# A DiT block on eight cores: the fourth late adaLN block is summed by VectorE, tables load early, and key rotation changes engines

## The chip, the cores and the metric

The kernel runs as one program on the 8 cores of a Trainium2 chip. Each core computes 64 of the 512 latent tokens and reads all weights from memory itself; there is no exchange between cores. The metric is the device time of the slowest core in microseconds (us), as the median of three runs.

## What is computed

One transformer layer in float32. The reference, cut to what matters here:

```python
mod   = silu(c)     @ w_ada + b_ada        # (6*2048): sh1, sc1, gt1, sh2, sc2, gt2
mod_c = silu(c_ctx) @ w_ada + b_ada
h  = rms_norm(x,  g_mix_pre) * (1 + sc1)  + sh1          # 512 latent tokens
hc = rms_norm(xc, g_mix_pre) * (1 + csc1) + csh1         # 256 context tokens
p  = h @ w_in;   pc = hc @ w_in[:, :KV_COLS]
# group A: keys and queries rms-normalised, rotated; attention over latent + context keys
# group B: keys and queries rotated; window of 128 plus context keys, one sink logit per head
# group C: gated depthwise convolution of width 3
y  = concat([oa, ob, oc]) @ w_out
x  = x + gt1 * rms_norm(y, g_mix_post)
h2 = rms_norm(x, g_ffn_pre) * (1 + sc2) + sh2
x  = x + gt2 * rms_norm((silu(h2 @ w_gate) * (h2 @ w_up)) @ w_down, g_ffn_post)
```

The model width is 2048 (16 chunks of 128 rows, KC), the FFN width 5632. The context stream's own update is not needed at this depth.

## The kernel before, in words

**Weights come as one stream.** SyncE (SP) walks a fixed list of loads, STREAM, nearly all of 1 MiB (128 x 2048 float32; those of the queries and of group C are 0.75 MiB), and puts each into one of up to 20 staging slots of 8 KiB per partition. A load is either a *unit* (kind "w"), used by TensorE (PE), or an *ada block row* (kind "a", `a0` to `a47`), used by VectorE (DVE). Which slot a load takes, and which earlier load must have been used before, is worked out ahead by `rings()` from `SLOT_LIVES`, a list of slots with the stretch of the stream in which each may be used: the slot that was taken longest ago is next. Slots share memory with other tiles, so some are only there for a while. SP issues in the order of the list, so one load that waits for its slot holds back all behind it.

**The units, in order.** U_0 to U_31: the columns of `w_ada` for sh1 and sc1, multiplied on PE. U_KV+0 to +3: the keys and values of group B, four chunks of `w_in` each, for the context tokens and the window. U_A+0 to +3: the keys and values of group A, for all 768 tokens. U_Q+0 to +15: the queries. U_C+0 to +15: group C, and between its units the attention (scores, softmax, values of six head tiles). U_O: `w_out`. U_P: the columns of `w_ada` for gt2, multiplied on PE with `silb`, silu(c) spread over 64 columns. U_G: gate and up. U_D: down.

**The ada rows** belong to the other late blocks (ADA_BLOCKS, before: sh2, sc2, gt1). VectorE adds each row block, times its silu(c) value, to an accumulator `acc` or `acc_first` of 128 x 2048; PE sums the 128 partitions later, for sh2 and sc2 as columns (`ada_columns`), for gt1 as a row beside the output projection (`g_row`). ADA_BEFORE says how many ada loads stand ahead of which unit.

**The keys.** Once the units of A are done, ScalarE (ACT) and VectorE copy them from PSUM to `rawA` (those of B to `rawB`). ACT squares A's keys, VectorE sums and finds the roots, ACT scales. GpSimd (POOL) rotates B's keys, then applies the gain to and rotates A's keys, from tables (`cosK`, `sinK`, `kgain`, `mask` and others) that ACT's queue loads behind its copies of `rawA`. PE turns the keys (`turn_keys`) between two units of the queries, given by PE_KEYS: B behind U_Q+5, A behind U_Q+13.

**Behind the output projection** stands a chain: squares, sum, root, x1, squares, sum, root, `diag`, turning, h2, without which U_G cannot start. PE runs U_P's units between its steps.

## Time and profile before

| | us |
|---|---|
| median of 3 runs | 953.38 |
| lowest, highest | 951.91, 958.78 |
| the profiled execution, as a run | 960.5 |
| its span (core 6, the slowest) | 958.7 |
| spans of the other cores | 935.3 (core 4) to 953.5 (core 3) |
| PE busy in the span | 693.2 (72%) |
| VectorE, ACT, GpSimd busy | 172.5, 100.5, 28.3 |
| DMA share from 240 to 300 us, over the eight cores | 0.61 to 0.68 |
| moved by DMA | 300.38 MB, mean 313 GB/s |

A stretch's row gives how long each engine was busy in it, the clock that PE was granted (1.00 is 2.4 GHz, 0.50 is 1.2 GHz, means in between), the mean busy share of the core's 16 DMA engines and what they moved. The chain is followed back from the last instruction, at each step to what released it. Of an instruction the timeline gives start and duration.

### The profile page before, as it was taken

The numbers are of one execution on the slowest core, as the hardware profiler recorded it, in microseconds if no ns is written. First come the engines' busy times: TensorE is split into PE (matmuls) and PEld (weight loads), VectorE is DVE, ScalarE is ACT, GpSimd is POOL, SyncE is SP. The second block draws the span as 40 slices with busy tenths as digits, with TensorE's granted clock in tenths as the row PEclk, the third lists the DMA queues.
The fourth block names the chain that finished last, engine by engine and source line by source line (L and its number), as shares of the span: only waits on it lengthen the run. The fifth ranks groups of instructions, "written<-read, shape, count | busy, mean of one in ns | idle before, by whom it ended". The sixth has DMA issues, their size and how long they took to land.

```text
span 958.7 us, 6521 instructions; the slowest of 8 cores (935.3 to 958.7 us)
## 1 busy us (share of the span) xinstructions
PE 693.2 (72%) x2809; PEld 244.9 (26%) x2809; DVE 172.5 (18%) x194; ACT 100.5 (10%) x161; POOL 28.3 (3%) x39
## 2 busy tenths in 40 slices
PE   2568579999999642999986666666666666666655
PEld 0123023333454221435332111121111222111111
DVE  0012035557444440132121100000000000000001
ACT  2441052000000110223110000000000010000000
POOL 2000001000000005100000000000000000000000
PEclk9987568878878765789999999999999999999998
DMA  8999999999686898897999999999999999999995
GB/s 258 332 340 344 330 327 296 335 323 326 213 259 203 265 307 291 267 342 282 262 346 346 340 334 337 346 345 327 345 343 343 331 334 339 340 339 337 341 338 181
DMA packets 49580, 300.38 MB, mean 313 GB/s; under 512 B 5476, under 2 KB 7440, under 8 KB 20624
## 3 DMA queue, kind: packets, MB, share of 16 engines
q1 hardware_dynamic: 46624, 296.37, 92.4%
q10 hardware_dynamic: 2288, 2.52, 1.2%
q0 software_dynamic: 640, 1.07, 0.5%
q8 instruction: 22, 0.36, 0.1%
q14 instruction: 6, 0.05, 0.0%
HBM read 299.43 MB, written 0.52 MB: 313 GB/s over the span
## 4 chain that ended last, share of the span: by engine, by line
DMA 61%; PE 33%; SPq 2%; ACT 1%; ACTq 1%; DVE 1%; POOL 1%; issue 0%; DVEq 0%
DMA stage<-in_w_up 19%; PE PS L1020 18%; DMA stage<-in_w_ada 14%; DMA stage<-in_w_down 14%; DMA stage<-in_w_gate 10%; PE PS L968 6%; DMA mask<-in_mask 4%; PE PS L1061 3%; PE PS L1138 1%; SPq L393 1%; PE PS L1025 1%; PE PS L1036 1%; PE PS L998 1%; ACTq L555 1%; PE PS L1106 1%; PE PS L1077 0%
## 5 line engine op out<-in xcount | busy, mean ns | idle before, releaser
L968 PE MATMUL PS<-stage,h 128*64 128x512 f32 (+1 forms) x768 | 173.6, 574 | 94.3 <-DMA stage<-in_w_gate 48.7
L1020 PE MATMUL PS<-stage,xT 128*128 128x512 f32 x320 | 173.3, 712 | 3.7 <-ACT xT L542 2.1
L968 PE MATMUL PS<-stage,hid 128*64 128x512 f32 x352 | 88.4, 624 | 47.0 <-DMA stage<-in_w_down 46.9
L968 PEld LDWEIGHTS PS<-stage,h 128*64 128x64 f32 x768 | 47.8, 137 | 217.4 <-DMA stage<-in_w_gate 80.3
L1020 PEld LDWEIGHTS PS<-stage,xT 128*128 128x128 f32 x320 | 71.8, 227 | 103.8 <-issue 100.6
L998 PE MATMUL PS<-stage,silp 128*32 128x512 f32 x256 | 53.8, 928 | 50.9 <-DMA stage<-in_w_ada 50.9
L734 DVE SCALAR_TENSOR_TENSOR acc<-stage,sil,acc 128x2048 f32<-128x2048 f32 x30 | 70.9, 2363 | 45.6 <-DMA stage<-in_w_ada 44.7
L968 PEld LDWEIGHTS PS<-stage,hid 128*64 128x64 f32 x352 | 22.0, 139 | 112.6 <-DMA stage<-in_w_down 81.4
L934 DVE COPY both<-PS 128x1024 f32<-128x1024 f32 (+1 forms) x3 | 3.4, 1134 | 255.7 <-PE PS L968 255.7
L968 PE MATMUL PS<-stage,own 128*64 128x384 f32 x128 | 30.7, 637 | 19.4 <-DMA stage<-in_w_in 18.7
L968 PE MATMUL PS<-stage,silb 128*64 128x512 f32 x128 | 30.9, 604 | 14.3 <-DMA stage<-in_w_ada 14.3
L734 DVE SCALAR_TENSOR_TENSOR acc_first<-stage,sil,acc_first 128x2048 f32<-128x2048 f32 x15 | 35.3, 2351 | 14.3 <-DMA stage<-in_w_ada 13.6
L1061 PE MATMUL PS<-stage,own 128*32 128x512 f32 (+1 forms) x256 | 33.7, 668 | 0.0
L488 ACT ACTIVATE both<-PS 128x1024 f32<-128x1024 f32 (+1 forms) x3 | 2.9, 952 | 256.4 <-PE PS L968 256.4
L968 PE MATMUL PS<-stage,oT 128*64 128x512 f32 x128 | 28.1, 594 | 0.0
L998 PEld LDWEIGHTS PS<-stage,silp 128*32 128x32 f32 x256 | 6.0, 130 | 83.2 <-DMA stage<-in_w_ada 73.2
L903 DVE TENSOR_TENSOR yg<-PS,grow 128x512 f32<-128x512 f32 x4 | 2.6, 686 | 137.0 <-ACT fjunk L653 127.4
L968 PEld LDWEIGHTS PS<-stage,own 128*64 128x64 f32 x128 | 10.6, 171 | 35.1 <-DMA stage<-in_w_in 21.2
L653 ACT ACTIVATE fjunk<-PS 128x512 f32<-128x512 f32 x2 | 1.2, 592 | 166.6 <-PE PS L968 166.6
L981 PEld LDWEIGHTS PS<-ident,xtok 128*128 128x128 f32 x96 | 14.2, 179 | 14.3 <-issue 12.5
L981 PE MATMUL PS<-ident,xtok 128*128 128x128 f32 x96 | 17.8, 345 | 0.0
L763 DVE COPY xT<-PS 128x512 f32<-128x512 f32 x12 | 8.3, 691 | 49.8 <-PE PS L981 49.8
(166 smaller groups left out, 328.9 us busy)
## 6 DMA issues: line engine op xcount, KB each, us to landing
stage<-in_w_ada SPq DMA_DIRECT2D x96, 1024.0 KB, 26.5
stage<-in_w_down SPq DMA_DIRECT2D x44, 1024.0 KB, 33.3
stage<-in_w_gate SPq DMA_DIRECT2D x32, 1024.0 KB, 33.8
stage<-in_w_up SPq DMA_DIRECT2D x32, 1024.0 KB, 33.3
stage<-in_w_in SPq DMA_DIRECT2D x32, 768.0 KB, 20.0
stage<-in_w_out SPq DMA_DIRECT2D x16, 1024.0 KB, 16.0
stage<-in_w_gate SPq DMA_DIRECT2D x16, 768.0 KB, 29.2
stage<-in_w_up SPq DMA_DIRECT2D x16, 768.0 KB, 26.6
```

The costliest lines, as they stand in the source:

```text
L393: load = lambda dst, src: sp.dma_start(dst, src).then_inc(stage_in[s], 16)
L555: ld = lambda dst, src: act.dma_start(dst, src).then_inc(table_in, 16)
L734: nc.vector.scalar_tensor_tensor(s[:], w[:], sil[:, k:k + 1], s[:], ALU.mult, ALU.add)\
L968: last = mm(PS[half_rows(h), bank + b, 0:n], x, w[:, c:c + n], start=start, stop=stop)
L981: last = nc.tensor.transpose(PS[:, 4 + g % 2, P * i:P * i + P], xtok[:, t, n:n + P], ident[:])
L998: last = mm(PS[32 * j:32 * j + 32, b, :], silp[:, k, :], w[:, BANK * j:BANK * j + BANK], start=(k == 0), stop=(k == KC - 1))
L1020: last = mm(PS[:, bank, :], xT[:, k, P * t:P * t + P], w[:, BANK * i:BANK * i + BANK], start=(k == 0), stop=(k == KC - 1))
L1025: last = mm(PS[half_rows(k % 2), EDGE_TILE, :], xT[:, k, WIN - OWN:WIN], w[:, BANK * i:BANK * i + BANK], start=(k < 2), stop=(k >= KC - 2))
L1036: last = mm(PS[:, COLS_BANK[b], q:q + 1], s[:, P * q:P * q + P], ones[:, 0:1], start=True, stop=True)
L1061: last = mm(PS[rows_, C_BANK + b, :], x[part], w[:, BANK * n:BANK * n + BANK], start=(k == 0), stop=(k == KC - 1))
L1106: mm(PS[r:r + m, 4, BANK - w:BANK], q, kT[:, kv, k0:k0 + w], start=True, stop=True)
L1138: last = mm(PS[:, 3, r:r + m], values_of(kv, i, rows_), pt[j % 2][0:rows_, i, r:r + m], start=(i == 0), stop=(i == len(cs) - 1))
```

## The change

There are four late blocks instead of three: ADA_BLOCKS gets block 5 (gt2), so the ada loads are `a0` to `a63`, and U_P's 16 units, `silb` and their matmuls are gone. Block 2 (gt1) gets an accumulator of its own, `acc_gate`, at the place of slot 8. 54 of the 64 ada loads stand ahead of U_Q+0 (before 43 of 48 ahead of U_Q+0, 5 ahead of U_Q+2) and two ahead of each of U_Q+1 to +5. Both column sums stand on PE behind the second and third unit of A and share PSUM bank 4; VectorE adds their bias in one instruction behind ada row 55, and PE's U_Q+0 waits for that (`mod_add`). Both rows (gt1, gt2) are summed behind U_O+1 and U_O+2. ACT issues the table loads as soon as x is turned, ahead of the modulated copies. ACT alone copies `rawB` and `rawA`. GpSimd rotates B's keys once `rawB` is there and does nothing for A's; VectorE scales A's keys, applies the gain and rotates them. PE turns B's keys behind U_Q+3 and A's behind U_Q+9. Memory moves: the tables go to the end of `xtok`, slot 11 to where they were.

```diff
-ADA_BLOCKS = (3, 4, 2)
+ADA_BLOCKS = (3, 4, 2, 5)
-ADA_BEFORE = {U_KV + 1: 4, U_KV + 2: 5, U_KV + 3: 5, U_A: 5, U_A + 1: 6, U_A + 2: 6, U_A + 3: 6, U_Q: 6}
-ADA_BEFORE[U_Q + 2] = ADA_END - sum(ADA_BEFORE.values())
+ADA_BEFORE = {U_KV + 1: 6, U_KV + 2: 6, U_KV + 3: 5, U_A: 6, U_A + 1: 7, U_A + 2: 8, U_A + 3: 8, U_Q: 8}
+ADA_BEFORE.update({U_Q + n: 2 for n in (1, 2, 3, 4, 5)})
-SLOT_LIVES = ([(s, 0, U_END, None) for s in range(9)] + [(9, 0, U_KV, None)] +
-              [(s, U_KV, U_A + 2, "x_used") for s in (14, 16, 17, 18, 19)] + [(11, U_KV, U_END, "x_used")] +
-              [(s, U_Q + 2, U_END, "kv_used") for s in (12, 13)] +
-              [(9, U_Q + 15, U_END, "ada_first_used")] +
-              [(s, U_O + 6, U_END, "attended") for s in (14, 15)] + [(10, U_P + 2, U_END, "gate_used")])
+SLOT_LIVES = ([(s, 0, U_END, None) for s in range(8)] + [(9, 0, U_KV, None)] +
+              [(s, U_KV, U_A + 2, "x_used") for s in (14, 16, 17, 18, 19)] +
+              [(s, U_Q + 2, U_END, "kv_used") for s in (11, 12, 13)] + [(9, U_Q + 3, U_END, "ada_first_used")] +
+              [(s, U_O + 6, U_END, "attended") for s in (14, 15)] + [(s, U_G + 2, U_END, "gate_used") for s in (8, 10)])
+ADA_AT_KEYS = 56
-PE_KEYS = (13, 5)
+PE_KEYS = (9, 3)
...
# ACT
+            act.wait_ge(x_turned, 4 * TT)
             ld = lambda dst, src: act.dma_start(dst, src).then_inc(table_in, 16)
             ld(cosK[:], a["rope_cos"].rearrange("(t p) n -> p t n", p=P))
...
-            act.wait_ge(rms, RSQRT_STEPS * (USE_K + 1))
-            for t in range(TT):
-                for h in range(2):
-                    normed = nc.scalar.activation(ks1[:, t, h, :], rawA[:, t, P * h:P * h + P], ACT.Copy,
-                                                  scale=kss[:, 2, 2 * t + h:2 * t + h + 1])
...
# VectorE
+            ada_steps(ADA_AT_KEYS)
+            dve.wait_ge(ada_sum, 2)
+            nc.vector.tensor_tensor(mod2[:].rearrange("p b k -> p (b k)"), PS[:, COLS_BANK, 0:2 * KC], colA[:, 3 * KC:5 * KC],
+                                    ALU.add).then_inc(mod_add, 1)
...
# PE
-            def ada_columns(b, part):
+            def ada_columns(b):
...
-                if u == U_A + 1:
-                    for part in range(4):
-                        ada_columns(0, part)
+                if U_A < u < U_A + 3:
+                    ada_columns(u - U_A - 1)
...
-                if k == 1:
+                if k in (1, 2):
                     pe.wait_ge(ada_used, ADA_END)
-                    halves(GATE_BANK, ones[:], acc, D, True, True).then_inc(g_row, 1)
+                    halves(GATE_BANK[k - 1], ones[:], (acc_gate, acc)[k - 1], D, True, True).then_inc(g_row, 1)
...
-            for u in range(U_P, U_G):
-                k = u - U_P
-                halves(P_BANK, silb[:, k, :], arrived(u), D, k == 0, k == KC - 1).then_inc(unit_used, 1)
-                if k == 0:
-                    pe.wait_ge(y_sq, 2)
-                    add_up(0)
-                if k == 2:
-                    pe.wait_ge(x1_sq, 2)
-                    add_up(1)
-                if k == 3:
-                    turn_x1()
+            pe.wait_ge(y_sq, 2)
+            add_up(0)
+            pe.wait_ge(x1_sq, 2)
+            add_up(1)
+            turn_x1()
```

SP's queue around the last unit of A's keys and values, before. The loads of 128x4x512 are such units, those of 128x2048 from `w_ada` ada rows; the number behind `stage` is the slot, and in brackets stands what the load waits for (`unit_used` is PE's count of used units).

```order
L393 DMA stage6_55<-in_w_in 128x4x512 [waits ada_used]
L393 DMA stage7_56<-in_w_ada 128x2048 [waits ada_used]
L393 DMA stage8_57<-in_w_ada 128x2048 [waits ada_used]
L393 DMA stage0_49<-in_w_ada 128x2048 [waits unit_used]
L393 DMA stage1_50<-in_w_ada 128x2048 [waits ada_used]
L393 DMA stage2_51<-in_w_ada 128x2048 [waits ada_used]
L393 DMA stage11_60<-in_w_ada 128x2048 [waits ada_used]
L393 DMA stage3_52<-in_w_in 128x1536 [waits ada_used]
L393 DMA stage4_53<-in_w_in 128x1536 [waits ada_used]
L393 DMA stage5_54<-in_w_ada 128x2048 [waits ada_used]
L393 DMA stage6_55<-in_w_ada 128x2048 [waits unit_used]
```

And now (one row further ahead stands U_A+2, in slot 2, eight loads ahead of the ada load into the same slot).

```order
L389 DMA stage2_51<-in_w_ada 128x2048 [waits unit_used]
L389 DMA stage3_52<-in_w_in 128x4x512 [waits ada_used]
L389 DMA stage4_53<-in_w_ada 128x2048 [waits ada_used]
L389 DMA stage5_54<-in_w_ada 128x2048 [waits ada_used]
L389 DMA stage6_55<-in_w_ada 128x2048 [waits ada_used]
L389 DMA stage7_56<-in_w_ada 128x2048 [waits ada_used]
L389 DMA stage0_49<-in_w_ada 128x2048 [waits ada_used]
L389 DMA stage1_50<-in_w_ada 128x2048 [waits ada_used]
L389 DMA stage2_51<-in_w_ada 128x2048 [waits ada_used]
L389 DMA stage3_52<-in_w_ada 128x2048 [waits unit_used]
L389 DMA stage4_53<-in_w_in 128x1536 [waits ada_used]
```

Before, eleven loads stood from U_A+3 to the ada row that takes its slot 6 again; now there are nine (slot 3), all slots in between are the eight of 0 to 7, and eight ada rows, not six, stand between U_A+3 and the queries.

VectorE where A's keys are due, before: the root between ada rows (`acc`), the rest of the ada rows, then the bias.

```order
L734 SCALAR_TENSOR_TENSOR acc_69<-stage5_54,sil_120,acc_69 128x2048
L810 TENSOR_REDUCE kss_130<-ks1_80 128x12
L697 TENSOR_SCALAR kss_130<-kss_130 128x12
L703 RECIPROCAL kss_130<-kss_130 128x12
L704 TENSOR_TENSOR kss_130<-kss_130 128x12
L705 TENSOR_TENSOR kss_130<-kss_130 128x12
L706 RECIPROCAL kss_130<-kss_130 128x12
L734 SCALAR_TENSOR_TENSOR acc_69<-stage6_55,sil_120,acc_69 128x2048
L734 SCALAR_TENSOR_TENSOR acc_69<-stage7_56,sil_120,acc_69 128x2048
L734 SCALAR_TENSOR_TENSOR acc_69<-stage8_57,sil_120,acc_69 128x2048
L734 SCALAR_TENSOR_TENSOR acc_69<-stage0_49,sil_120,acc_69 128x2048
L741 TENSOR_TENSOR mod2_124<-PS,colA_118 128x16
```

And now, in the same place.

```order
L713 SCALAR_TENSOR_TENSOR acc_69<-stage0_49,sil_120,acc_69 128x2048
L713 SCALAR_TENSOR_TENSOR acc_69<-stage1_50,sil_120,acc_69 128x2048
L782 TENSOR_TENSOR ks1_81<-rawA_79,kss_130 128x6x128 x2
L787 TENSOR_TENSOR ks1_81<-ks1_81,kgain_89 128x6x128 x2
L713 SCALAR_TENSOR_TENSOR acc_69<-stage3_52,sil_120,acc_69 128x2048
L349 TENSOR_TENSOR ks2_82<-ks1_81,sinK_86 128x4x2x32 x4
L794 TENSOR_TENSOR ks1_81<-ks1_81,cosK_85 128x4x128 x2
L797 TENSOR_TENSOR ks1_81<-ks1_81,ks2_82 128x4x128 x2
L713 SCALAR_TENSOR_TENSOR acc_69<-stage4_53,sil_120,acc_69 128x2048
L713 SCALAR_TENSOR_TENSOR acc_69<-stage6_55,sil_120,acc_69 128x2048
```

Twelve instructions on A's keys (`ks1`, two heads each, the swap in halves) stand between the ada rows; the bias of both column sums stands ahead of the root, and five ada rows follow.

PE from the second unit of A on, before.

```order
L1020 MATMUL PS<-stage11_60,xT_75 128x512 x24
L1036 MATMUL PS<-ones_116,acc_69 128x1 x16
L1020 MATMUL PS<-stage0_49,xT_75 128x512 x24
L1020 MATMUL PS<-stage6_55,xT_75 128x512 x24
L968 MATMUL PS<-stage3_52,own_76 64x384 x4
L968 MATMUL PS<-stage4_53,own_76 64x384 x4
L968 MATMUL PS<-stage1_50,own_76 64x384 x4
L968 MATMUL PS<-stage2_51,own_76 64x384 x4
```

And now, from the same unit on.

```order
L1001 MATMUL PS<-stage14_63,xT_76 128x512 x24
L1015 MATMUL PS<-ones_116,acc_69 128x1 x16
L1001 MATMUL PS<-stage2_51,xT_76 128x512 x24
L1015 MATMUL PS<-ones_116,acc_first_70 128x1 x16
L1001 MATMUL PS<-stage3_52,xT_76 128x512 x24
L949 MATMUL PS<-stage4_53,own_77 64x384 x4
L949 MATMUL PS<-stage7_56,own_77 64x384 x4
L949 MATMUL PS<-stage2_51,own_77 64x384 x4
L949 MATMUL PS<-stage5_54,own_77 64x384 x4
```

The second column sum (16 columns, `acc_first`) stands ahead of A's last unit instead of in four parts between the queries' units.

## Rows read from the trace of the kernel before

**Rows 1.** The page's chain that ended last, by line.
```profile
DMA stage<-in_w_up 19%; PE PS L1020 18%; DMA stage<-in_w_ada 14%; DMA stage<-in_w_down 14%; DMA stage<-in_w_gate 10%; PE PS L968 6%; DMA mask<-in_mask 4%; PE PS L1061 3%; PE PS L1138 1%; SPq L393 1%; PE PS L1025 1%; PE PS L1036 1%; PE PS L998 1%; ACTq L555 1%; PE PS L1106 1%; PE PS L1077 0%
```

**Rows 2.** Stretches of core 6: busy time by engine, granted clock, DMA share, GB/s.
```profile
132.00:239.00 107.00, 104.98 (x209) 41.82 (x210) 63.77 (x30) 19.73 (x34) 2.77 (x1) 0.80 0.99 321
239.00:297.00 58.00, 58.00 (x130) 27.60 (x129) 26.38 (x13) 0.59 (x1) 0.00 (x0) 0.78 0.69 218
297.00:323.00 26.00, 25.68 (x49) 10.46 (x47) 7.33 (x4) 0.28 (x1) 0.00 (x0) 0.81 0.86 262
323.00:376.00 53.00, 14.22 (x64) 6.38 (x64) 17.74 (x14) 7.09 (x18) 5.85 (x8) 0.59 0.96 299
376.00:402.00 26.00, 25.70 (x118) 12.88 (x118) 0.17 (x1) 2.90 (x4) 11.50 (x11) 0.68 0.75 251
418.00:464.00 46.00, 45.24 (x309) 23.83 (x305) 11.44 (x31) 16.66 (x33) 2.10 (x4) 0.91 0.86 297
491.00:948.00 457.00, 301.46 (x1318) 85.27 (x1314) 16.62 (x28) 11.69 (x20) 0.00 (x0) 0.99 0.99 338
```

**Rows 3.** The chain in order of time: start us, us, what.
```profile
126.41 1.98 PE PS L998 x8
...
132.34 17.83 PE PS L1020 x32
150.18 2.26 PE PS L1025 x8
152.44 17.02 PE PS L1020 x32
...
211.97 26.81 PE PS L1020 x48
...
239.98 25.43 PE PS L1020 x48
265.40 5.49 PE PS L1036 x32
...
330.84 39.07 DMA mask<-in_mask
...
948.07 1.96 PE PS L968 x8
```

**Rows 4.** Landing times of the loads issued from 230 to 345 us.
```profile
DMA to landing us min/median/max: 5.6/18.6/32.0
```

**Rows 5.** Timeline of VectorE: start us, us, what, how many.
```profile
134.10 1.29 DVE L732 TENSOR_SCALAR acc<-stage,sil 128x2048 f32<-128x2048 f32 x1 [3.24 <-DMA stage<-in_w_ada]
...
200.30 2.35 DVE L734 SCALAR_TENSOR_TENSOR acc_first<-stage,sil,acc_first 128x2048 f32<-128x2048 f32 x1 [1.89 <-DMA stage<-in_w_ada]
...
406.29 0.95 DVE L822 TENSOR_TENSOR qraw<-qraw,qss 64x768 f32<-64x768 f32 x1
```

**Rows 6.** DMA queues, 324 to 372 us: packets, MB, share of 16 engines.
```profile
q1 hardware_dynamic: 2269, 13.45, 86.2%
q10 hardware_dynamic: 1808, 0.95, 10.6%
```

**Rows 7.** The same view, 440 to 480 us.
```profile
q10 hardware_dynamic: 468, 1.56, 15.8%
q0 software_dynamic: 320, 1.05, 11.3%
```

**Rows 8.** Timeline of GpSimd: two rows of core 6, one of core 0.
```profile
150.31 2.77 POOL L450 COPY own<-xT 128x1056 f32<-128x1056 f32 x1 [143.69 <-ACT xT L542]
...
374.30 1.94 POOL L474 TENSOR_TENSOR rawB<-rawB,ks 128x384 f32<-128x384 f32 x2
...
150.95 1.09 POOL L450 COPY own<-xT 128x1056 f32<-128x1056 f32 x1 [144.33 <-ACT xT L542]
```

**Rows 9.** Timeline of VectorE behind the output projection.
```profile
493.86 1.29 DVE L903 TENSOR_TENSOR yg<-PS,grow 128x512 f32<-128x512 f32 x2 [9.57 <-ACT junk L653]
...
507.26 0.69 DVE L922 TENSOR_TENSOR h<-h,mod 128x512 f32<-128x512 f32 x1
```

More of the change, by code:

```diff
@@ L40 @@
 U_O = U_C + KC
-U_P = U_O + KC
-U_G = U_P + KC
+U_G = U_O + KC
 GROUPS = ((0, 2048), (2048, 2048), (4096, 1536))
@@ L200, in hybrid_block @@
         gprow2 = sb("gprow2", [P, HALF], R_X + 28672)
-        silb = sb("silb", [P, KC, OWN], R_OWN)
-        h2 = sb("h2", [P, KC, OWN], R_T + 16384)
-        both = [sb(f"both{n}", [P, HALF], R_T + 20480 + 4096 * n) for n in range(2)]
-        sg = sb("sg", [P, KC, OWN], R_T + 28672)
-        hid = sb("hid", [P, FFN // P, OWN], R_T + 32768)
-        fjunk = sb("fjunk", [P, HALF], R_T + 44032)
+        h2 = sb("h2", [P, KC, OWN], R_T + 24576)
+        both = [sb(f"both{n}", [P, HALF], R_T + 28672 + 4096 * n) for n in range(2)]
+        hid = sb("hid", [P, FFN // P, OWN], R_T + 36864)
+        sg = sb("sg", [P, KC, OWN], R_X + 40960)
+        fjunk = sb("fjunk", [P, HALF], R_X + 45056)
         at = [R_SMALL]
@@ L238, in hybrid_block @@
         diag = small("diag", [P, P])
+        ksB = small("ksB", [P, 3, 2, P])
         mx = small("mx", [P, 8])
@@ L413, in _ @@
                     load(to[:, 0:QC], v_in[:, k, n:n + QC])
-                elif u < U_P:
+                elif u < U_G:
                     load(to[:, :], v_out[:, u - U_O, :])
-                elif u < U_G:
-                    load(to[:, :], v_ada[:, u - U_P, 5 * D:6 * D])
                 elif u < U_D:
@@ L545, in _ @@
             act.wait_ge(unit_used, U_A)
-            for j in (0, 1, 2):
+            for j in range(5):
                 copy_(rawB[:, j, :], PS[:, j, :]).then_inc(kv_act, 1)
@@ L654, in squares @@
                                          accum_out=tss[:, n, b:b + 1]).then_inc(done, 1)
-            act.wait_ge(unit_used, U_P)
+            act.wait_ge(unit_used, U_G)
             squares(0, lambda b: PS[:, Y_BANK + b, :], junk, y_sq)
@@ L720, in ada_steps @@
                     b, k = divmod(n, KC)
-                    s = acc_first if b == 1 else acc
+                    s = (acc, acc_first, acc_gate, acc)[b]
                     w = stage[SLOT["a", n]]
@@ L1027, in kv_unit @@
                 last.then_inc(unit_used, 1)
-            def ada_columns(b, part):
-                if part == 0:
-                    pe.wait_ge(ada_used, KC * b + KC)
-                    pe.wait_ge(kv_dve, 4 if b else 2)
+            def ada_columns(b):
+                pe.wait_ge(ada_used, KC * b + KC)
                 s = acc_first if b else acc
-                for q in range(4 * part, 4 * part + 4):
-                    last = mm(PS[:, COLS_BANK[b], q:q + 1], s[:, P * q:P * q + P], ones[:, 0:1], start=True, stop=True)
-                if part == 3:
-                    last.then_inc(ada_sum, 1)
+                for q in range(KC):
+                    last = mm(PS[:, COLS_BANK, KC * b + q:KC * b + q + 1], s[:, P * q:P * q + P], ones[:, 0:1],
+                              start=True, stop=True)
+                last.then_inc(ada_sum, 1)
             for u in range(U_KV, U_A):
@@ L1065, in turn_keys @@
             def turn_keys(b):
-                pe.wait_ge(kdone, 2 * (1 - b) + 2)
+                pe.wait_ge(kb_done if b else ka_done, 2)
                 for s in range(2):
@@ L1162, in _ @@
             pe.wait_ge(o_kept, len(TILES))
-            for u in range(U_O, U_P):
+            for u in range(U_O, U_G):
                 k = u - U_O
```

171 lines of the change are left out of this document (77 added, 94 removed).

## The prediction

> **What bounds the kernel now.** I read the page's chain first, then the stretches, then the chain in order of time. Two thirds of the chain are weights on their way, a fifth is L1020, the keys and values [rows 1]. The table of stretches says when: from 491 to 948 us the DMA engines are 0.99 busy at 338 GB/s and PE is only two thirds busy, so that stretch costs what its bytes cost. From 132 to 402, and from 418 to 464, the DMA share falls below 1 [rows 2]. If the end waits for bytes, each microsecond in which the DMA engines idle earlier is one lost. The idle parts (length times one minus share) are, in the order of the table, 1.1, 18.0, 3.6, 2.1, 6.5 and 6.4: 37.7 us. The chain in order of time names the causes: PE works through the units of A without a break (239.98 on) while SP waits for its slots, and later PE waits for B's keys, which wait for the table loads, 39.07 us from issue to landing [rows 3].
>
> **What the change does to the stream.** It adds no byte and removes none: U_P's 16 MiB become ada rows, and they stand where the DMA engines idle. So the sum is a walk along the stream: when does U_Q+0 land, and what is left then.
>
> *Pace.* Ada rows 0 and 17 are 20 loads apart and were started 66.2 us apart, 3.31 us a load [rows 5]. I take 3.26: the byte rate of that stretch, 321 GB/s, gives 3.27 [rows 2], and later loads were a little closer.
>
> *Tables.* They took 10.6% of 48 us of the 16 engines, 5.1 us, for under 1 MB [rows 6]. Now they run while the first 32 units load. Those are on the path (PE's last one starts at 126.41 [rows 3]), so everything behind comes 5.0 us later: unit 31 lands at 131.4, PE starts on B at 137.3 instead of 132.3. The time comes back later, since the same 5 us leave the queries' stretch.
>
> *B and A.* A unit of B costs 19.3 us (17.02 + 2.26), the first 20.1 (132.34 to 152.44); one of A 25.4, the first 26.8, then 1.2 for the fold; a column sum costs 5.5 [rows 3]. A load into a dry queue needs 5.6 us at least to land [rows 4]; I take 5.8. B's first unit ends at 157.4. Its slot goes to ada row 6, nine loads behind unit 31; the load ahead of that landed at 131.4 + 8 x 3.26 = 157.5, so row 6 lands at 163.2 instead of 160.7, **2.5 us idle**. (Before, with one slot more, the load behind this unit stood a place further back.) The loads of B's second to fourth unit are 8, 15 and 21 behind unit 31, A's are 28, 36, 45 and 54 behind. With 3.26 each, plus 2.5 behind row 6, they end at 176.8, 202.1 and 221.7, A's first three (fold and sums in) at 253.2, 284.1 and 315.0; the matmuls of the third end at 309.5. Here SP's order shows the catch: the ada row ahead of U_A+3 goes into U_A+2's slot and is issued only then. The load ahead of it landed at 303.4. So it lands at 315.3 instead of 306.7, **8.6 us idle**. U_A+3 lands at 318.6 and ends at 344.1. The seven loads behind it last to 341.4, the eighth needs its slot and lands at 349.9 instead of 344.7, **5.2 us idle**. U_Q+0 lands at 352.4.
>
> *Behind it.* PE uses U_Q+0 only when ada row 55 is added and the bias is done, at about 361; that is hidden, as the first load into a query unit's slot stands eight further on, is due at 376.8, and so can be issued as late as 371. From 352.4 on I find no dry queue. Left are 10 ada rows, 15 x 0.75 and 16 x 0.75 MiB: 33.25 MiB at 3.2 us (q1: 13.45 MB in 86.2% of 48 us, 325 GB/s [rows 6]), 106.4. Then 16 + 88 + 44 = 148 MiB at 338 GB/s [rows 2], 3.10 each, 458.8. Then the small row loads behind the attention, 15.8 + 11.3% of 40 us [rows 7], 10.8. The last load lands at 928.4. Before, the last unit started at 948.07 [rows 3] and the span ended at 958.7, 10.7 with the load's end just ahead. **Span 939.1.**
>
> *The other way round:* 37.7 idle before, 16.3 now: 21.4 less, 937.3. The two differ by 1.8; I keep 939.1, 19.6 us less.
>
> **Edits that I cost at nothing, and their cover.** VectorE's 16 more adds (2.35 each, 37.6) fill waits: an add is shorter than a load (2.35 against 3.26). In a run of eight ada rows and a unit it has 9 x 3.26 - 8 x 2.35 = 10.5 us to spare. A's keys on VectorE have no row here. Nearest below is 0.95 for 768 elements [rows 5]: four of 768, four of 256 and four of 512 give 7.8; above, GpSimd's 11.50 from 376 on were this work [rows 2]. I take 7.8, to the same engine nearer. With A's last unit at 344.1, then copies, squares, root and three ada rows between, A's keys stand by 384, at the latest 388; PE turns them behind U_Q+9, near 406. Without that cover each microsecond would be PE's, not the stream's. ACT copies 4 tiles more (2.2 us), while PE waits for U_Q+0. The second column sum costs PE 5.5 ahead of A's last unit; it is in the walk. The two gate rows on PE (eight matmuls each, 1.96 [rows 3]) lie where PE waits for loads. The chain to h2 lasted 493.86 to 507.95 [rows 9]. It loses U_P's cover, and PE then stands still for some 15 us; but 14 slots ahead are 14 x 3.10 = 43 us of loads, and PE needs 2.0 us for a unit [rows 3] against 3.1 to land, so it catches up. Attention's 46 us hold nine units of C; SP then needs slots 12 loads back, and those are free 12 us or more ahead of need.
>
> *GpSimd beside VectorE.* B's keys took GpSimd 6.3 us (from the table's landing at 369.9 to 376.2 [rows 3, 8]), with VectorE idle; now they stand amid ada adds. GpSimd's copy of `own` took 2.77 us on core 6 and 1.09 on core 0 [rows 8], and on core 6 ada adds ran beside it. At that ratio 6.3 becomes 16, ending near 270, with PE asking at 379: nothing in the sum. The Trainium skill (SBUF — State Buffer, "Summary: rules for kernel authors") says a VectorE instruction with two SBUF inputs and a GpSimd one that reads SBUF block each other fully; GpSimd's longer copy agrees, VectorE's side no row here shows. By that rule VectorE too could lose up to those 6.3 us, which speaks against the move. The spare 10.5 us hold them, so the sum stays at 939.1 by both.
>
> **Against the median.** The profiled execution lasted 960.5, 1.8 over its span, and lies 7.1 over the median. By difference the new median is 953.4 - 19.6 = 933.8. But if bytes bind all cores, the slow execution gains more than the typical one and the new time is 939.1 + 1.8 = 940.9 for every run. I take the middle, **937**.
>
> **Rivals.**
> - *The forecast*, 0.58: three dry spells, all else hidden. Own range 931 to 944.
> - *The short ring costs nothing*, 0.13: the loads run ahead enough, or PE's units end sooner. All 37.7 us come back: 16.3 less, 921. Against it: SP's order, where the ada row stands behind the unit in the same slot.
> - *More dry spells*, 0.20: SP waits in the same way at the loads that take the slots of U_Q+0, +1 and +2, or already ahead of U_A+2. One more costs 8.6 us, two 17.2: 946 to 954. For it: U_Q+0 waits for VectorE's 56 adds, which itself waits for loads; a cycle of waits, with 7 us or more to spare by my walk.
> - *Slower than before*, 0.06: the same place, VectorE late. If ada row 55 is added at T instead of 361, all from the eighth load behind U_Q+0 comes T - 369 later. To eat 20 us, VectorE must end at 389: 56 adds and nothing else from 138 on, 4.5 us each. The decision point is far: adds took 2.35 [rows 5].
> - *The change doesn't do what it says*, 0.03: key rotation and tables move, but the stall at 323 to 376 stays for lack of loads and the 16 MiB only shift it; the gain is only the 18.0 idle of 239 to 297 less the 16.3 of dry spells, 2 us: 952.
>
> Could the idleness of one core have fed another, so that filling it gains less? From 240 to 300 all eight cores idled alike (shares 0.61 to 0.68), so the 18.0 us there fed nobody; only the 12.9 of 376 to 402 and 418 to 464 could have. That makes the cores more equal after, as the 940.9 above has it. The Trainium skill (HBM Reference, "Specifications") says that the two cores of a pair share their memory and that one streaming alone runs above its share; which cores pair up, and how much it was, no row here shows.
>
> **How the numbers follow.** Faster by over 1% (about what a measurement of this kernel can tell; below 943.9): all of the forecast and the second case: 0.71. Within 1% (up to 962.9): the third and the last: 0.23. Slower: 0.06. The range, 920 to 949, leaves out the upper half of the third case, the last two and some of the second.
>
> **What would show it.** In the profile after: DMA share near 1 from 132 to 480 but for gaps near 303 to 315 and 342 to 350 and a small one near 158; U_A+3 starting some 4 us after the column sum on a load; PE idle between the queries' units, waiting for ada-paced loads and once for the bias; no wait for a table by GpSimd; no wait of PE for keys; B's start near 137; U_G's first unit 15 us behind the last of U_O with the DMA share unbroken. I am wrong if the share in 240 to 350 is below 0.85, or if SP's longest waits lie behind U_Q+0.

## The result, and the profile after

| | before | after |
|---|---|---|
| median, runs beside each other | 953.87 us | 946.48 us |
| the profiled execution's span | 958.7 (core 6) | 946.2 (core 5) |
| mean of the eight spans in it | 948.4 | 938.8 |

The ratio is 0.9935, 95% interval 0.9915 to 0.9955: 0.65% faster, so within the 1% that the forecast took for what a measurement of this kernel can tell. (Executions in which one die ran longer at a lower clock are left out, here and below.) Forecast were 937 us and 1.7%. The time lies inside the range, the size of the gain does not lie near the forecast, and "within 1%" had a chance of 0.23.

The stretches of the slowest core after, in the columns of [rows 2] (the last one ends earlier, with the loads):

```profile
132.00:239.00 107.00, 88.04 (x183) 34.73 (x176) 55.67 (x29) 21.80 (x37) 1.09 (x1) 0.75 0.91 297
239.00:297.00 58.00, 58.00 (x130) 27.20 (x129) 40.47 (x17) 0.59 (x1) 13.27 (x8) 0.78 1.00 333
297.00:323.00 26.00, 24.68 (x72) 12.79 (x70) 9.85 (x5) 0.00 (x0) 0.00 (x0) 0.79 0.39 153
323.00:376.00 53.00, 28.59 (x56) 11.94 (x58) 26.85 (x15) 4.74 (x8) 0.00 (x0) 0.66 0.79 271
376.00:402.00 26.00, 14.04 (x46) 4.95 (x42) 22.20 (x22) 1.30 (x2) 0.00 (x0) 0.54 0.99 339
418.00:464.00 46.00, 42.96 (x256) 15.33 (x253) 10.37 (x21) 11.04 (x17) 0.00 (x0) 0.81 1.00 333
491.00:937.00 446.00, 363.66 (x1391) 105.48 (x1390) 23.04 (x47) 14.61 (x26) 2.08 (x4) 0.80 0.99 336
```

The stretch that stood at share 0.69 before, 239 to 297 us, is full (1.00, 333 GB/s), and from 376 on the queue never falls dry again. But, slowest core against slowest core, 132 to 239 went from 0.99 to 0.91, 297 to 323 from 0.86 to 0.39, and 323 to 376 from 0.96 to 0.79. The idle parts are now 9.6, 0, 15.9, 11.1, 0.3, 0 and (by 0.99) 4.5 us. Without the last that is 36.9 us, and it was 37.7. The idle time was moved, not removed. Over 240 to 350 us the share was 0.79 to 0.84 on all eight cores: below the 0.85 that the forecast had named as the sign of its being wrong.

The chain in order of time, the same core (start us, us, what):

```profile
105.06 38.16 DMA stage<-in_w_in
143.26 18.67 PE PS L1001 x32
161.94 2.28 PE PS L1006 x8
...
168.46 22.86 DMA stage<-in_w_in
191.37 18.55 PE PS L1001 x32
...
290.86 26.68 PE PS L1001 x48
317.92 10.88 DMA stage<-in_w_in
328.85 26.61 PE PS L1001 x48
355.47 6.31 DMA stage<-in_w_ada
```

B's first unit starts at 143.26, on a load that was issued at 105.06. SP's queue goes on behind that unit (ended at 164.2), and the third unit of B, issued at 168.46, starts at 191.37, after a wait of PE. The third unit of A ends at 317.5; U_A+3 is issued at 317.92 and starts at 328.85. The last piece is the eighth load behind U_A+3, issued when that unit has ended at 355.5. All three dry spells stand where the walk put them, and all three are longer.

The spans, with the mean granted clock:

```profile
core 0: 942.6 us, clock 0.890
core 1: 930.8 us, clock 0.888
core 2: 932.2 us, clock 0.884
core 3: 945.9 us, clock 0.880
core 4: 932.1 us, clock 0.777
core 5: 946.2 us, clock 0.770
core 6: 946.1 us, clock 0.774
core 7: 934.1 us, clock 0.778
```

Each of the pairs (0, 1), (2, 3), (4, 5), (6, 7) has one core at 931 to 934 and one at 943 to 946. Over the seven runs the later core of a pair stood at 942.4 on average, the earlier at 930.9, and the slowest core, which is the metric, at 945.7. My 939.1 was added up for the slowest core, with 21.4 us less idle time on it; that it lies beside the mean core's 938.8 is chance.

### The profile page after: what moved, and what is told of

It reads as the page before. It is cut to its first block, busy times and chain, and to the rows that moved or that the text cites. A ratio compares the mean times of both kernels' runs of the same rounds, so it can differ in the third digit from the quotient of the medians.

```text
span 946.2 us, 6295 instructions; the slowest of 8 cores (930.8 to 946.2 us)
## 1 busy us (share of the span) xinstructions
PE 729.6 (77%) x2689; PEld 253.0 (27%) x2689; DVE 215.1 (23%) x216; ACT 98.8 (10%) x153; POOL 22.5 (2%) x29
## 4 chain that ended last, share of the span: by engine, by line
DMA 64%; PE 31%; DVE 2%; SPq 1%; ACT 1%; issue 0%; ACTq 0%; DVEq 0%
DMA stage<-in_w_up 16%; DMA stage<-in_w_in 15%; PE PS L1001 15%; DMA stage<-in_w_down 14%; DMA stage<-in_w_ada 12%; PE PS L949 9%; DMA stage<-in_w_gate 6%; PE PS L1039 2%; PE PS L1112 1%; SPq L389 1%; DVE acc L713 1%; PE PS L1080 1%; PE PS L979 1%; PE PS L1015 1%; PE PS L1101 1%; PE PS L1006 0%
## 5 line engine op out<-in xcount | busy, mean ns | idle before, releaser
L949 PE MATMUL PS<-stage,h 128*64 128x512 f32 (+1 forms) x768 | 202.6, 665 | 47.9 <-DMA stage<-in_w_up 28.3
L1001 PE MATMUL PS<-stage,xT 128*128 128x512 f32 x320 | 175.8, 720 | 25.3 <-DMA stage<-in_w_in 25.3
L949 PE MATMUL PS<-stage,hid 128*64 128x512 f32 x352 | 103.4, 719 | 27.8 <-DMA stage<-in_w_down 27.4
L949 PEld LDWEIGHTS PS<-stage,h 128*64 128x64 f32 x768 | 54.4, 153 | 191.8 <-issue 80.7
L949 PE MATMUL PS<-stage,own 128*64 128x384 f32 x128 | 34.1, 679 | 39.4 <-DMA stage<-in_w_in 20.7
L949 PEld LDWEIGHTS PS<-stage,hid 128*64 128x64 f32 x352 | 24.5, 154 | 105.6 <-DMA stage<-in_w_down 67.8
L713 DVE SCALAR_TENSOR_TENSOR acc_gate<-stage,sil,acc_gate 128x2048 f32<-128x2048 f32 x15 | 36.6, 2438 | 31.7 <-DMA stage<-in_w_ada 31.3
L1039 PE MATMUL PS<-stage,own 128*32 128x512 f32 (+1 forms) x256 | 36.3, 701 | 1.3 <-DMA stage<-in_w_in 1.2
L949 PE MATMUL PS<-stage,oT 128*64 128x512 f32 x128 | 34.4, 700 | 0.0
L949 PEld LDWEIGHTS PS<-stage,own 128*64 128x64 f32 x128 | 10.4, 177 | 61.5 <-DMA stage<-in_w_in 31.4
L962 PEld LDWEIGHTS PS<-ident,xtok 128*128 128x128 f32 x96 | 14.8, 183 | 14.9 <-issue 13.1
## 6 DMA issues: line engine op xcount, KB each, us to landing
stage<-in_w_in SPq DMA_DIRECT2D x32, 768.0 KB, 25.8
```

The source lines that it names most:

```text
L713: nc.vector.scalar_tensor_tensor(s[:], w[:], sil[:, k:k + 1], s[:], ALU.mult, ALU.add)\
L949: last = mm(PS[half_rows(h), bank + b, 0:n], x, w[:, c:c + n], start=start, stop=stop)
L962: last = nc.tensor.transpose(PS[:, 4 + g % 2, P * i:P * i + P], xtok[:, t, n:n + P], ident[:])
L1001: last = mm(PS[:, bank, :], xT[:, k, P * t:P * t + P], w[:, BANK * i:BANK * i + BANK], start=(k == 0), stop=(k == KC - 1))
L1039: last = mm(PS[rows_, C_BANK + b, :], x[part], w[:, BANK * n:BANK * n + BANK], start=(k == 0), stop=(k == KC - 1))
```

## The experiments

They ran in four later groups, each with its own runs of the kernel before beside them, in which that kernel took 943, 943, 934 and 943 us, not 954. Ratios are to those. "Idle" is the length of a stretch times one minus its DMA share, over 14 stretches from 0 to 900 us, as a mean over the eight cores: 35.9 us before and 36.0 after in the first two traces.

### The same two kernels elsewhere

The kernel before and the changed kernel, unchanged, once more.

> The kernel before, unchanged, for its own trace on the chip on which the other kernels of this group run. By either theory its time is that of the comparison itself, ratio 1.00. Mean idle time of the cores' DMA engines (length of a stretch times one minus share, summed) near the 35.9 us of the first trace, some 21 us of it from 236 to 300 us. The spans of the two cores of a pair (0 and 1, 2 and 3, ...) some 6 us apart.

> The changed kernel, unchanged. If the pair theory holds (dry spells hit one core of a pair more than the other, and the slowest core pays for that), the mean idle time is near 36 us again, the two cores of each pair end 10 to 13 us apart, and the ratio to before lies near 0.993, as first measured. If the kernel instead profited from the chip it was first measured on, the ratio lies at 1.00 to 1.01, since its variants with one part undone gave 0.996 to 1.008 on another chip.

> The changed kernel, unaltered, as the measure for this group. Clock theory: where the kernel before is at its fastest (some 934 to 944), its PE keeps up with the stream, the change has little idle time to fill, and its own dry spells remain: ratio 1.003 to 1.010. If the first ratio (0.9935) was the typical one and the second an outlier, it lies below 1.00.

Measured: before 0.9991 (0.9959 to 1.0023), idle 15.5 us. Changed: 946.5 us, 1.0042 (1.0026 to 1.0057), idle 25.7, and in another group 948.0 us, 1.0078 (1.0053 to 1.0103). The pairs lay 12.3 us apart, those of the kernel before 5.8. That is not the 0.993 and 36 us of the pair theory. The changed kernel takes 946 to 948 us in all three groups that have it, and the kernel before 954 in the first and 943 here, but that doesn't mean that only the one depends on where it runs. The groups differ in two things. One is the rate of a full stream: from 540 to 900 us, at share 1.00, the mean of the eight cores is 338.6 GB/s before and 340.1 after in the first group, 338.4 to 339.1 in the four kernels traced in the group of 934 us, and 335.9 to 337.1 in the other three groups. Two rows of it, slowest cores, this group's kernel before and a kernel of the group of 934 us (e7):

```profile
540.00:900.00 360.00, 229.93 (x1024) 64.90 (x1020) 6.82 (x6) 7.20 (x8) 0.00 (x0) 1.00 0.99 336
540.00:900.00 360.00, 239.43 (x1072) 68.57 (x1068) 6.81 (x6) 7.20 (x8) 0.00 (x0) 1.00 1.00 340
```

The 300.4 MB take 894 us at 336 and 886 at 339 (an estimate), which is most of the step from 943 to 934. For the changed kernel the first group's faster stream (some 8 us) hid that it stood idle there 10.3 us longer than here. So times of different groups can't be compared; ratios can. The other thing is PE. The kernel before, here (slowest core; the columns of the stretches):

```profile
239.00:297.00 58.00, 56.93 (x157) 26.97 (x156) 34.50 (x17) 0.00 (x0) 0.00 (x0) 1.00 1.00 322
297.00:323.00 26.00, 3.66 (x18) 1.06 (x16) 15.68 (x13) 7.37 (x18) 0.00 (x0) 0.65 0.99 325
```

The changed kernel beside it:

```profile
239.00:297.00 58.00, 52.43 (x141) 24.57 (x140) 37.51 (x17) 0.59 (x1) 10.12 (x8) 0.94 1.00 331
297.00:323.00 26.00, 17.16 (x64) 9.73 (x63) 13.46 (x6) 0.00 (x0) 0.00 (x0) 0.85 0.70 226
```

In [rows 2] PE was granted 0.78 in the first of these stretches and was busy for all of its 58 us; here 1.00, it has done the units of A by 300 us, and the DMA engines are 1.00 busy instead of 0.69. A unit of A took 20.9 us here and 25.4 in the first group [rows 3]. There is hardly any idle time here (2.6 us from 236 to 300, mean of the cores, where it was 21.3) for the change to fill, while its dry spells at 132 to 172 and 297 to 345 us remain. The group of 934 us streams as fast as the first. Against it the first group's kernel before took 20 us more, and its idle time was 20.4 us longer than here.

### Is it PE's pace?

To have the first group's pace in these, each unit of A got 30 matmuls instead of 24 and each of B 20 instead of 16 (some products are computed twice, so that keys and values are not the reference's), in two kernels here and two further down, and half of that in one:

```diff
-                    for t, bank in zip(tiles, banks):
+                    more = 1 if u < U_A else 2 - i % 2
+                    for n, (t, bank) in enumerate(zip((*tiles[:more], *tiles), (*banks[:more], *banks))):
```

> The kernel before with more work on PE: each unit of A has 30 matmuls instead of 24, each of B 20 instead of 16 (the first tile or two are multiplied twice, so keys and values are no longer those of the reference). At the clock of this chip a unit of A took 20.9 us, and 30 matmuls make 26.1, what it took on the first chip at a clock of 0.79 (25.4). Clock theory (the first chip's before was 10 us slower because PE, at a lower clock, fell behind the stream from 240 to 300 us): idle there grows from 2.6 to some 20 us, the time to 950 to 954, ratio 1.007 to 1.012. Rival (the chips' memories differ, PE does not matter): ratio 1.000 to 1.002.

> The kernel before with half of the additional work: 27 instead of 24 matmuls for each unit of A, 18 instead of 16 for each of B (keys and values are not those of the reference). Theory smooth: the rise is half of what the full work gave, 12 to 16 us, ratio 1.012 to 1.018. Theory threshold: below the point at which PE never pauses its granted clock stays at 0.95 or above and a unit of A takes 23.5 us, less than the 22 to 25 us that its seven or eight loads take, so the rise is under 4 us, ratio under 1.005, with the clock in 239 to 297 us above 0.9.

> The same additional matmuls in the changed kernel. Clock theory: the changed kernel took the same time on both chips (946.5), so it takes 945 to 950 here, and now stands 3 to 8 us below the kernel before with the same work, though unaltered it stands 3.5 us above. Idle in 300 to 365 us grows from 11.5 to about 20 us, as in the first trace. Rival: 946 to 947, and 3 us or more above the kernel before with the same work.

Measured: before with the full work 963.1 us, a single run of five; against 933.9 it makes 1.031. With half of the work 950.3, 1.0102 (1.0080 to 1.0124), idle 22.7. The changed kernel with the full work 956.7, 1.024 (1.0212 to 1.0268), idle 41.8. Die by die, over all five runs of each, the order is the same: the slowest core's span was 955.6 to 961.2 us (middle 958.7) on the six dies of the kernel before whose cores all had a mean clock of 0.93 or more, and 952.7 to 957.0 (middle 954.4) on the ten of the changed kernel.

Core 5 of the kernel before with the full work, one of the six at the higher clock (its span 954.6):

```profile
239.00:297.00 58.00, 58.00 (x155) 27.07 (x154) 28.01 (x14) 0.59 (x1) 0.00 (x0) 0.97 0.72 234
297.00:323.00 26.00, 26.00 (x62) 11.58 (x61) 7.50 (x4) 0.00 (x0) 0.00 (x0) 1.00 0.84 262
```

That is the picture of [rows 2], share 0.72 and 0.84 for 0.69 and 0.86, at a clock of 0.97: PE's pace alone is enough to make it. The changed kernel with the same work, slowest core:

```profile
239.00:297.00 58.00, 58.00 (x156) 27.08 (x155) 38.30 (x17) 0.59 (x1) 13.30 (x8) 0.97 1.00 332
297.00:323.00 26.00, 25.81 (x85) 13.28 (x83) 12.27 (x6) 0.00 (x0) 0.00 (x0) 1.00 0.41 161
```

The first stretch is full, the second dry, as in the first trace after. And 956.7 to 963.1 is 0.993 (0.996 by the middles of the dies), near the ratio first measured (0.9935), where the unaltered kernels stand at 1.004 to 1.008. The sign of this change hangs on how long PE takes for the units of keys and values. For the kernel before I had expected 8 to 11 us more; it was 29 by the one run. Idle accounts for 22.5 of it (38.0 on those six cores, 15.5 in the unaltered kernel's trace, of another group); the rest is open. Half of the work gave 7.4 us, with 7.2 more idle: more than the under 4 of a threshold, less than the 12 to 16 of a smooth rise.

### The dry spells: what they cost, and what ends them

The changed kernel's five slots in x's memory are there from U_KV to U_A+2. Two of its dry spells come from the two ends: at the beginning the slot of B's first unit is taken again ahead of the five fresh ones, since their place in the list is equal, and at the end a load has to take U_A+2's. Three kernels move the ends, the third both (with X_ADA to match, so that ACT's copies of rawA wait for the rows in these slots):

```diff
-              [(s, U_KV, U_A + 2, "x_used") for s in (14, 16, 17, 18, 19)] +
+              [(s, U_KV - 4, U_Q, "x_used") for s in (14, 16, 17, 18, 19)] +
...
-X_ADA = sum(n for u, n in ADA_BEFORE.items() if u <= U_A + 2)
+X_ADA = sum(n for u, n in ADA_BEFORE.items() if u <= U_Q)
```

Only the end (to U_Q):

> The changed kernel with the five slots 14 and 16 to 19 usable up to U_Q instead of up to U_A+2 (the copies into rawA wait for the 54 ada rows ahead of it). Nothing else. Theory T: SP no longer waits for the unit eight loads back, so the dry spells at 300 to 325 us (16 us on the slowest core) and 345 to 362 (11 us) go; the DMA share from 170 to 480 is 0.98 or more, and the time falls by 18 to 26 us: ratio 0.966 to 0.975. B's late start stays. Rival M (memory or PE binds there): the loads come earlier but PE, the adds or the memory rate take the gain back, and the ratio stays above 0.985.

Only the beginning (from U_KV-4):

> Of the two ends of the five slots' life only the first is moved: they are there from U_KV-4, and end at U_A+2 as in the changed kernel. The walk takes away the dry spell at B's first unit and keeps those ahead of U_A+3 and of the eighth load behind it. Theory A (a dry spell is time lost once, and it also sets the distance between a pair's cores): idle in 152 to 172 us falls from 5.7 to under 1, the ratio comes down from 1.004 to 0.996 to 0.999, pairs 6 to 10 us apart. Theory C (what the first spell gives is lost at the later ones, as the stream only runs further ahead of PE there): idle behind 290 us grows by what 152 to 172 lost, and the ratio stays above 1.001.

Both:

> The five slots of x's memory (14, 16 to 19) are there from U_KV-4 to U_Q instead of from U_KV to U_A+2, so that neither ada row 6 waits for B's first unit nor a row ahead of U_A+3 for U_A+2. Walk along the stream: no dry spell is left between 130 and 350 us. Theory A (a dry queue is time lost, and dry spells drive the cores of a pair apart): mean idle time falls to 8 to 12 us, the pairs end less than 6 us apart, ratio 0.980 to 0.988. Theory B (the time is set by a rate that is shared, so filling idle time lowers the rate of the rest): idle falls as well, the mean GB/s of the busy stretches falls by 1 to 2 %, ratio 0.995 to 1.00.

| | ratio | interval | idle us | pair apart us |
|---|---|---|---|---|
| changed, two groups | 1.0042, 1.0078 | 1.0026 to 1.0103 | 25.7, 26.1 | 12.3, 12.4 |
| only the end | 0.9961 | 0.9926 to 0.9997 | 18.4 | 10.4 |
| only the beginning | 1.0075 | 1.0048 to 1.0103 | 25.8 | 12.8 |
| both | 0.9920 | 0.9900 to 0.9940 | 10.9 | 6.4 |

The end alone missed my 0.966 to 0.975 by far, and both missed the 0.980 to 0.988 of theory A.

The slowest core of the kernel with both ends moved:

```profile
239.00:297.00 58.00, 53.19 (x144) 25.02 (x143) 37.28 (x17) 0.59 (x1) 10.12 (x8) 0.94 0.99 332
297.00:323.00 26.00, 22.56 (x72) 11.79 (x71) 16.77 (x8) 0.00 (x0) 0.00 (x0) 0.87 0.99 336
```

Share 0.99 where it was 0.70. In one group with the changed kernel it takes 934.95 against 946.45, 11.5 us less for 14.8 us less idle. Both theories were half right: dry time is mostly time lost, and the pairs come together (6.4 us), but a part does not come back on each core: what the busy time exceeds its bytes at 338 GB/s rose from 11.4 to 15.0 us. Moving the beginning alone gives nothing by its ratio (theory C): idle at 152 to 172 us goes from 5.7 to 0.2, and at 236 to 300 it rises to 5.8. A stream that is never dry early runs into the next occupied slot earlier. Three spells are one: the stream is ahead of PE by more loads than there are slots.

### Is the moved work needed at all?

The kernel before got the same long slots, unaltered and with the full additional work on PE, and the changed kernel with long slots got that work too.

> The kernel before, its five slots in x's memory there from U_KV-4 to U_Q instead of from U_KV to U_A+2 (row 25 instead of 24 is added ahead of VectorE's copies of rawA). Theory R (the ring, not the moved work, is what decides): SP no longer waits from 236 to 325 us, the mean idle falls from 15.5 to 10 to 12 us, the ratio to 0.992 to 0.998. Theory W (only more VectorE work in this stretch and earlier keys fill the queue): idle and time as before, ratio 0.999 to 1.002, since the wait for B's keys (345 to 420 us) is untouched.

> The kernel before with the long slots and the full additional work on PE (30 and 20 matmuls). Theory R: the slots take up PE's delay as they do in the changed kernel with the same slots and work (933.5, ratio 0.998), so the ratio is below 1.015 instead of 1.03. Theory W: with seven loads for each unit of A that PE needs 26 us or more for, the queue stands still however long the ring is: ratio 1.025 or more.

> The same additional matmuls with the five slots there from U_KV-4 to U_Q. If the longer life has room enough for a slow PE, as the walk says (no dry spell with 25.4 us for a unit of A), the time stays within 3 us of 935, 15 us below the kernel before with the same work. If a PE that falls behind makes dry spells whatever the ring, it is 940 or more.

Measured: 0.9976 (0.9949 to 1.0003), 1.0263 (1.0244 to 1.0282) and 0.9978 (0.9952 to 1.0004). With the tests before:

| ratio to before | slots short | slots long |
|---|---|---|
| PE as it is: before | 1.00 | 0.998 |
| PE as it is: changed | 1.004, 1.008 | 0.992 |
| PE slower: before | 1.031 (one run) | 1.026 |
| PE slower: changed | 1.024 | 0.998 |

Neither half is worth much alone; together they take 0.8% off with a fast PE and about 3% (0.998 to 1.031, the latter from one run) with a slow one. Theory R of the test with slow PE, that long slots alone take up its delay, is wrong. The kernel before with long slots and slow PE, and the changed one, in this order:

```profile
239.00:297.00 58.00, 58.00 (x151) 27.18 (x151) 36.07 (x17) 0.59 (x1) 0.00 (x0) 0.94 0.99 327
297.00:323.00 26.00, 26.00 (x62) 11.46 (x61) 0.00 (x0) 0.00 (x0) 0.00 (x0) 1.00 0.03 14
```

```profile
239.00:297.00 58.00, 58.00 (x159) 27.25 (x159) 41.26 (x18) 0.59 (x1) 14.91 (x8) 1.00 0.91 300
297.00:323.00 26.00, 26.00 (x80) 13.71 (x80) 15.39 (x7) 0.00 (x0) 0.00 (x0) 0.92 0.96 323
```

With long slots alone the first stretch is full and the next is empty (share 0.03, 14 GB/s), on all eight cores at the same time. SP has then issued everything ahead of the queries, the first two query units and one ada row, and stands at a row that takes the slot of U_A+3, which PE holds until 326 us. SP's waits from 230 to 360 us (total, times, longest):

```profile
SPq L393 <- PE PS L1021: 80.2, 3, 43.0
```

The changed kernel has nine rows more ahead of U_A+3, and with the long slots the load that takes its slot stands thirteen behind it instead of ten. These loads are what SP issues while PE works. This is what the change is worth, and its own short ring hid it.

### Tables and bias

The tables behind ACT's copies of rawB (some 225 us) instead of with x's turning, in the changed kernel, with slots to U_Q, and with slots long at both ends:

```diff
-            act.wait_ge(x_turned, 4 * TT)
-            ld = lambda dst, src: act.dma_start(dst, src).then_inc(table_in, 16)
...
                 copy_(rawB[:, j, :], PS[:, j, :]).then_inc(kv_act, 1)
+            ld = lambda dst, src: act.dma_start(dst, src).then_inc(table_in, 16)
```

> The changed kernel with one thing undone in part: ACT issues the nine table loads behind its copies of rawB (near 230 us), not when x is turned (near 92). Theory T (tables on the path and a short ring): in the changed kernel the tables ran beside the first 32 units and B's first unit; on the four slow cores PE started B at 141 to 143 us instead of 132. Undone, PE starts B at 132 to 133 on every core, B's first unit ends at 152 to 153, the dry spell at 152 to 170 shrinks from 8-10 us to under 3, the spans of the eight cores draw together, and the time falls by 5 to 10 us: ratio to the kernel before 0.983 to 0.988. The two dry spells at 300 to 325 and 345 to 362 stay at 15 to 25 us together. Rival R (only the ring counts): the same bytes have to pass anyway and PE waits at the ring in both, so the time stays within 2 us of the changed kernel, ratio 0.991 to 0.996.

> Both edits: tables behind the copies of rawB, and the five slots up to U_Q. Theory T: no dry spell is left but a small one at B's first unit; the tables cost the 5 us of DMA time that they need anywhere, since the stream is full where they now run; B starts at 132. The time falls by 20 to 30 us against the changed kernel, ratio 0.960 to 0.970, at most 5 us below the run with the ring alone. Rival R: the tables' place does not matter, same time as with the ring alone within 1 us.

> As the kernel with the five long slots, and the tables are loaded behind ACT's copies of rawB as well (near 225 us). Theory A with tables that cost the same wherever they stand: within 2 us of the kernel with early tables. If early tables delay B's first unit on one core of each pair and this sets the slowest core, this kernel is 4 to 8 us faster than that one and its pairs lie closer together. If late tables hurt (they run amid ada rows), it is 4 us slower or more.

Measured: 1.0084 (1.0068 to 1.0100), 0.9994 (0.9973 to 1.0015) and 0.9932 (0.9909 to 0.9954). Each is 0.1 to 0.4% above its neighbour with early tables, about the interval. Idle at 152 to 172 us falls (2.0, 1.4 and 0.1 for 5.7, 5.0 and 0.3), and rises elsewhere. In the first of them PE starts B at 133.8 to 136.9 us, so early tables do delay it, but the 5 to 10 us that I had expected back do not come. The tables cost about the same wherever they stand.

The bias one step earlier (ADA_AT_KEYS 54 instead of 56), so that PE's first query unit waits for two rows less:

> The changed kernel with ADA_AT_KEYS 54 instead of 56: the bias of the column sums, for which PE's U_Q+0 waits, and the root of A's keys stand two ada rows earlier on VectorE. Theory T: PE starts U_Q+0 some 5 us earlier and nothing else moves, as the queries' units are paced by loads: time within 1.5 us of the changed kernel, ratio 0.992 to 0.995. Rival C (the cycle of waits between PE, VectorE and SP behind U_Q+0 costs time): 5 us or more are gained, ratio under 0.989.

Measured: 1.0055 (1.0040 to 1.0070), between the two values of the changed kernel. That wait is hidden, though it ends at 374 us.

## Why the prediction was wrong, step by step

- *Pace, unit 31, B's start.* Unit 31's matmuls ran at 131.02 (131.4 forecast). B was to start at 137.3; it did at 137.7 to 138.4 on cores 1, 2, 4 and 7, and at 141.7 to 143.3 on the others. **The tables' 5.0 us** were right as a sum of bytes' time and wrong in whom they hit. The queues of core 5 and of core 4, 92 to 144 us (packets, MB, share of the 16 engines):

```profile
q1 hardware_dynamic: 2419, 14.82, 86.0%
q10 hardware_dynamic: 1808, 0.95, 12.4%
```

```profile
q1 hardware_dynamic: 2560, 15.87, 89.6%
q10 hardware_dynamic: 1808, 0.95, 8.8%
```

  The tables' 0.95 MB took 6.4 us of one core's engines and 4.6 of its partner's, and B began at 143.26 on core 5 and at 137.79 on core 4.

- **The size of the dry spells** (2.5, 8.6 and 5.2, sum 16.3) is the step that failed. Measured on the slowest core, for which the walk was made, 9.6, 15.9 and 11.1, sum 36.6; as the mean of the cores, 6.8 at 152 to 172, 2.4 and 13.1 at 236 to 325, 2.9 and 4.0 at 325 to 365: 29.2. The places and their order were right; U_A+3 landed at 328.85 instead of 318.6. What was off is when PE is done with the unit that holds the slot. By the chain above B's first unit ended at 164.2 (walk 157.4), U_A+2's matmuls at 317.5 (309.5) and U_A+3 at 355.5 (344.1): 6.8, 8.0 and 11.4 us late, for spells that were 7.1, 7.3 and 5.9 us longer. PE was late because B began late (0.4 to 6 us, by core), because of a wait of 7.9 us for U_KV+2, which the first spell had made late, and because each of A's last two units took 26.6 to 26.7 us, not 25.4. Loads came sooner, too (333 GB/s at 239 to 297 are 3.15 us a load where the walk had 3.26), and made up for the first spell: the stream ran dry at 303 to 305 us, where the walk had it, and then waited for a later PE.

- **The sum of idle time.** 21.4 us were to be saved. The mean of the cores says 35.9 to 36.0. That the mean span still fell by 9.7 us is not from idle time: what the busy time exceeded bytes at 338 GB/s fell from 12.6 to 2.8 us. Part of that is seen in a pair. Core 4 and its partner core 5 around the last dry spell:

```profile
325.00:345.00 20.00, 19.49 (x38) 7.90 (x36) 10.77 (x6) 0.47 (x1) 0.00 (x0) 0.81 0.61 199
345.00:365.00 20.00, 4.41 (x16) 1.70 (x16) 12.59 (x12) 4.27 (x8) 0.00 (x0) 0.60 0.98 375
```

```profile
325.00:345.00 20.00, 16.16 (x29) 7.03 (x30) 11.29 (x6) 0.00 (x0) 0.00 (x0) 0.71 0.99 352
345.00:365.00 20.00, 10.44 (x20) 4.01 (x18) 7.73 (x4) 4.53 (x7) 0.00 (x0) 0.72 0.46 150
```

  When core 4 is dry, core 5 moves 352 GB/s; when core 5 is dry, core 4 moves 375, against 336 to 340 where both run. The two were dry in turn, so a part of one's idle time served the other; how much of the 9.8 us that is was not measured. The forecast put this aside because before all cores were idle at the same time; after they no longer were. By the Trainium skill (HBM Reference, the text under "Specifications") the two cores of a pair share their memory, and one that streams alone gets more than its share; the trace agrees, with these numbers.

- *Behind U_Q+0.* No dry spell from 365 on, as forecast, though ada row 55 was added at 373.6 instead of 361; earlier bias changes nothing. Tables, PE's two gate rows, and the pause ahead of h2 (share 0.99 through it) show no cost, as forecast.

- *A's keys on VectorE*, forecast 7.8 us, ended by 384 to 388: 7.65 (1.82 + 1.83 + 1.42 + 1.29 + 1.29), ended at 391.8, and PE found them ready.

```profile
381.71 1.82 DVE L782 TENSOR_TENSOR ks<-rawA,kss 128x768 f32<-128x768 f32 x2
383.56 1.83 DVE L787 TENSOR_TENSOR ks<-ks,kgain 128x768 f32<-128x768 f32 x2
...
387.69 1.42 DVE L349 TENSOR_TENSOR ks<-ks,sinK 128x256 f32<-128x256 f32 x4
389.15 1.29 DVE L794 TENSOR_TENSOR ks<-ks,cosK 128x512 f32<-128x512 f32 x2
390.48 1.29 DVE L797 TENSOR_TENSOR ks<-ks,ks 128x512 f32<-128x512 f32 x2
```

- *B's keys on GpSimd*, forecast 16 us beside the adds: 13.3, and hidden.

```profile
260.80 6.34 POOL L349 TENSOR_TENSOR ksB<-rawB,sinK 128x192 f32<-128x192 f32 x4 [104.80 <-ACT rawB L472]
267.21 2.93 POOL L454 TENSOR_TENSOR rawB<-rawB,cosK 128x384 f32<-128x384 f32 x2
270.22 4.00 POOL L458 TENSOR_TENSOR rawB<-rawB,ksB 128x384 f32<-128x384 f32 x2
```

  VectorE's adds beside it took 2.44 to 3.06 us instead of 2.35. By the Trainium skill (SBUF — State Buffer, "Summary: rules for kernel authors") whichever of the two issues second is blocked in full, VectorE too. Here nearly all of the loss fell on GpSimd, 7 us over its 6.3, and some 2 us on VectorE's five adds; that the one engine caused the other's loss was not tested by itself.

- *Against the median.* I took the middle of two ways. The profiled execution of before, 7.1 over its median, was not typical; the way by absolute time was the better one (946.2 + 1.8 = 948.0, 1.5 over the new median) and would have given 940.9: 3.9 of the miss of 9.5 us. That the time still lay inside the range is luck: of the 21.4 us less idle time that it was to come from, 0.8 came on the slowest core.

The rival "more dry spells" (0.20, 946 to 954) names the time that came, but not its reason: there was no fourth spell, the three were longer. And a ratio above 1.00, as in the other groups, comes from the same three spells, not from a late VectorE as my rival had it. What I lacked was the question what the forecast rests on. Of 37.7 us idle, 18.0 stood in a stretch with PE at a granted clock of 0.78; a PE at 0.97 or more leaves 2.6 of the 21.3 (mean of the cores), and then the change has nothing to give. The clock stood in [rows 2]; but no row of it says how high it would be elsewhere.

Left open: why PE was granted 0.78 in the first group where the others show 0.97 to 1.00 at the same work, why a full stream moves 339 GB/s in two groups and 336 to 337 in three, and which of two partners gets ahead. Nor was it tried to change PE's clock itself; its pace was changed by matmuls.

## What to carry to other kernels

Work moved into idle time of a queue is worth what the queue can take: count slots between a load and the slowest consumer ahead of it, and lengthen the ring in the same step. Here each alone gave under 1% or a loss, both together 0.8 to about 3%. Idle time that comes from a throttled engine belongs to the clock, so measure both kernels where the clock is high before you book it. Compare kernels within a group of runs only, and look at the rate of the full stream in each. And where two partners drift apart, the later one sets the time.
